# Splitting the weighted sum of gathered expert rows differently beside the attention steps

## The diff under test

The row work in the 20 attention steps of groups 1, 2 and 3 is split anew: of the two rows of each of these 60 steps TensorE adds the even one and VectorE the odd one. Elsewhere TensorE still adds three of four rows. Tables say for every row which engine owns it and how many rows of either kind come before it; the waits count by these tables. No buffer, transfer or order of steps is changed.

```diff
+def attention_pairs():
+    pairs, unit = set(), 0
+    for g in range(1, NG):
+        for stage, jobs in STAGES:
+            n = jobs * ROOMS[g][stage]
+            if stage == "head":
+                pairs.update(range(unit - 1, unit + n - 1))
+            unit += n
+    return pairs
+
+HEAD_PAIRS = attention_pairs()
+ROWS = SEQ * EXPERTS // P
+
+OWNED = [n % ROWS_A_TURN < OWN and not (n // 2 in HEAD_PAIRS and n % 2) for n in range(ROWS)]
+OWN_BEFORE = [sum(OWNED[:n]) for n in range(ROWS + 1)]
+ADDED_BEFORE = [n - OWN_BEFORE[n] for n in range(ROWS + 1)]
...
-                if m >= 0 and m % ROWS_A_TURN < OWN:
-                    pool.wait_ge(mm_set, own_rows(m + 1))
+                if m >= 0 and OWNED[m]:
+                    pool.wait_ge(mm_set, OWN_BEFORE[m + 1])
                 elif m >= 0:
-                    pool.wait_ge(ax_set, m // ROWS_A_TURN + 1)
+                    pool.wait_ge(ax_set, ADDED_BEFORE[m + 1])
...
-                            if n % ROWS_A_TURN < OWN:
-                                m = own_rows(n)
+                            if OWNED[n]:
+                                m = OWN_BEFORE[n]
...
-                        if n < 0 or n % ROWS_A_TURN >= OWN:
+                        if n < 0 or not OWNED[n]:
                             continue
-                        b, k, m = n // EXPERTS, n % EXPERTS, own_rows(n)
+                        b, k, m = n // EXPERTS, n % EXPERTS, OWN_BEFORE[n]
...
-                    if 1 <= p <= PAIRS and (2 * p - 1) % ROWS_A_TURN >= OWN:
+                    if 1 <= p <= PAIRS and not OWNED[2 * p - 1]:
                         add_row(2 * p - 1)
```

More of the change, by code:

```diff
@@ L77 @@
 ROOMS = [ROOM] + [dict((stage, n - (FEWER.get(stage, 0) if g == 1 else 0)) for stage, n in ROOM.items()) for g in range(1, NG)]
+STAGES = [("x", 1), ("xT", 2 * HB), ("c", 3), ("kr", 1), ("gc", 2), ("hx", 2), ("gb", 2), ("q", 2 * HB), ("kv", 2 * HB),
+          ("qT", 2 * HB), ("head", HH + 4), ("oT", HB), ("wo", 2 * HB), ("hT", 1), ("ca", 2 * HB), ("pT", 1), ("cb", 2 * HB),
+          ("nT", 1), ("pq", 4), ("ps", 2 * HB)]
+def attention_pairs():
[12 more added lines that the diff above has]
+ADDED_BEFORE = [n - OWN_BEFORE[n] for n in range(ROWS + 1)]
 POOL_CONSTS = 23
@@ L470, in part_gates @@
             return gate[:, b % 2, hd * TOPK:(hd + heads) * TOPK]
-        def own_rows(n):
-            return n // ROWS_A_TURN * OWN + min(n % ROWS_A_TURN, OWN)
         def take(gen, n=1):
@@ L1300, in add_sums @@
             def add_sums(b):
-                dve.wait_ge(mm_set, own_rows((b + 1) * EXPERTS))
-                dve.wait_ge(ax_set, (b + 1) * EXPERTS // ROWS_A_TURN)
+                dve.wait_ge(mm_set, OWN_BEFORE[(b + 1) * EXPERTS])
+                dve.wait_ge(ax_set, ADDED_BEFORE[(b + 1) * EXPERTS])
                 dve.tensor_tensor(acc_v[:, b % 2, :], acc_v[:, b % 2, :], acc, ALU.add).then_inc(sums_out, 1)
@@ L1324, in add_row @@
                 b = n // EXPERTS
-                if n % EXPERTS == ROWS_A_TURN - 1:
+                if ADDED_BEFORE[n] == ADDED_BEFORE[b * EXPERTS]:
                     dve.wait_ge(h_in[b % 2], 16 * (b // 2 + 1))
                 dve.wait_ge(av_set, n + 1)
-                if n >= ROWS_A_TURN:
-                    dve.wait_ge(ax_set, n // ROWS_A_TURN)
+                if ADDED_BEFORE[n]:
+                    dve.wait_ge(ax_set, ADDED_BEFORE[n])
                 dve.scalar_tensor_tensor(out=acc_v[:, b % 2, :], in0=rows[n % RR][:, D:2 * D],
```

## What the kernel has to compute

```python
def block(args):                       # one block of 128 tokens
    xb, eb, gb = args
    u_sel = jnp.take(u_experts, eb, axis=0)
    a = jax.nn.gelu(jnp.einsum('td,thkd->thk', xb, u_sel)) * gb
    v_sel = jnp.take(v_experts, eb, axis=0)
    return jnp.einsum('thk,thkd->td', a, v_sel)
```

## The kernel as it stood

| what | value |
|---|---|
| median of 3 runs | 3383.1 us (3378.64 to 3386.36) |
| profiled execution: its time / its span | 3388.06 us / 3386.2 us |
| granted TensorE clock, mean | 0.911 |
| TensorE busy | 2759.6 us (81%) |
| VectorE busy | 2181.5 us (64%) |
| ScalarE busy | 1380.2 us (41%) |
| GpSimd busy | 1213.0 us (36%) |
| HBM traffic | 368 GB/s over the span |

### Profiler output for the unedited kernel

The page is one execution under the profiler, slowest core; times in us unless marked ns, Lnnn a source line. Parts: engine busy times, 40 slices in busy tenths (PEclk is TensorE's granted clock), DMA queues, the critical chain, the costliest instruction groups (busy, mean ns, idle before and its releaser), DMA issues.

```text
span 3386.2 us, 29336 instructions
## 1 busy us (share of the span) xinstructions
PE 2759.6 (81%) x8208; PEld 1483.3 (44%) x8208; DVE 2181.5 (64%) x4716; ACT 1380.2 (41%) x3711; POOL 1213.0 (36%) x1051
## 2 busy tenths in 40 slices
PE   8988878888888799788888688798888766676666
PEld 7664545454345364453335354464335222222222
DVE  2021277786665868666775867776775877777765
ACT  1122143484533344573533333683533343333333
POOL 0000032443434444234434334334343445454443
PEclk9988988999989899899999899899998888888888
DMA  6323399999999999899999999989999999999998
GB/s 253 147 79 118 135 392 357 409 377 411 421 414 403 402 427 420 335 338 400 419 426 417 390 397 398 353 340 385 424 414 392 427 424 427 427 422 418 427 427 344
DMA packets 187458, 1247.42 MB, mean 368 GB/s; under 512 B 22048, under 2 KB 31264, under 8 KB 41376
## 3 DMA queue, kind: packets, MB, share of 16 engines
q0 software_dynamic: 147456, 1073.81, 77.4%
q1 hardware_dynamic: 36384, 154.98, 11.7%
q10 hardware_dynamic: 3456, 16.78, 1.2%
HBM read 1224.77 MB, written 20.71 MB: 368 GB/s over the span
## 4 chain that ended last, share of the span: by engine, by line
PE 40%; DMA 34%; DVE 10%; issue 6%; ACT 5%; POOL 3%; DVEq 1%; ACTq 1%; another core or an unknown queue 0%; SPq 0%; POOLq 0%
DMA rows<-in_experts,idx 27%; PE ps L921 16%; PE ps L954 8%; PE ps L940 7%; DVE rows L1319 3%; DMA wbuf<-in_w_conv 3%; POOL rows L621 3%; DVE acc_v L1330 2%; PE ps L979 2%; DMA wbuf<-in_w_o 1%; ACT L781 1%; PE ps L1113 1%; PE ps L907 1%; DMA wbuf<-in_w_ckvr 1%; PE ps L992 1%
## 5 line engine op out<-in xcount | busy, mean ns | idle before, releaser
L621 POOL DMA_INDIRECT rows<-in_experts,idx x1024 | 1209.2, 1181 | 2148.6 <-PE ps L921 1165.1
L921 PE MATMUL ps<-rows,diag 128*128 128x512 f32 x3072 | 1588.3, 658 | 347.9 <-ACT diag L674 316.5
L1319 DVE CUSTOM_DVE_ANT_0 rows<-rows,hn 128x1024 f32<-128x1024 f32 x1024 | 1236.3, 1224 | 634.5 <-DMA rows<-in_experts,idx 615.0
L921 PEld LDWEIGHTS ps<-rows,diag 128*128 128x128 f32 x3072 | 619.9, 210 | 1159.4 <-issue 597.9
L663 ACT ACTIVATE gelu<-dots 128x1 f32<-128x1 f32 x1024 | 206.6, 202 | 1379.8 <-DVE dots L1319 1355.0
L954 PE MATMUL ps<-T,wbuf 128*128 128x256 f32 x1600 | 390.4, 395 | 69.3 <-DMA wbuf<-in_w_conv 34.9
L954 PEld LDWEIGHTS ps<-T,wbuf 128*128 128x128 f32 x1600 | 312.8, 197 | 171.8 <-issue 52.4
L940 PE MATMUL ps<-wbuf,T 128*128 128x512 f32 x768 | 363.9, 613 | 20.3 <-ACT T L829 8.2
L674 ACT ACTIVATE diag<-ident,weight 128x128 f32<-128x128 f32 x768 | 308.5, 402 | 72.7 <-PE ps L921 7.6
L667 ACT ACTIVATE weight<-gelu,gate 128x1 f32<-128x1 f32 x1024 | 301.8, 295 | 75.0 <-DVE gate L1298 3.0
L1330 DVE SCALAR_TENSOR_TENSOR acc_v<-rows,weight,acc_v 128x1024 f32<-128x1024 f32 x256 | 328.0, 1281 | 1.1 <-ACT weight L667 1.1
(11 more groups left out here) (201 smaller groups left out, 1834.2 us busy)
## 6 DMA issues: line engine op xcount, KB each, us to landing
wbuf<-in_w_conv SPq DMA_DIRECT2D x24, 1024.0 KB
wbuf<-in_w_o SPq DMA_DIRECT2D x16, 1024.0 KB
wbuf<-cross_a SPq DMA_DIRECT2D x16, 1024.0 KB
wbuf<-cross_b SPq DMA_DIRECT2D x16, 1024.0 KB
wbuf<-in_w_pq SPq DMA_DIRECT2D x16, 1024.0 KB
rows<-in_experts,idx POOLq DMA_INDIRECT x1024
wbuf<-in_w_cq SPq DMA_DIRECT2D x8, 768.0 KB
wbuf<-in_w_ckvr SPq DMA_DIRECT2D x8, 576.0 KB
```

Source lines behind the costliest of these rows:

```text
L621: pool.indirect_dma_start(out=rows[n % RR][:], out_offset=None, in_=w["experts"][:, :], in_offset=bass.IndirectOffsetOnAxis(ap=idx[:, b % ...
L921: mm = pe.matmul(ps[:, 6 + half, :], diag[:, m % DIAGS, :], rows[n % RR][:, D + half * HALFC:D + (half + 1) * HALFC], start=(k == 0), stop ...
L1319: dve.tensor_tensor_reduce(out=rows[n % RR][:, 0:D], in0=rows[n % RR][:, 0:D], in1=hn[:, b % 3, :], scale=1.0, scalar=0.0, op0=ALU.mult, o ...
```

## Expected

A TensorE-ScalarE loop was taken to pace groups 2 and 3, with idle transfers bounding the gain at 34 us; 10 us each there, 2 in group 1 and 3 outside the windows make 25 us: 3358 us, between 3338 and 3380.

## Measured

Run time went down by 0.92%.

| | before | changed |
|---|---|---|
| median, 5 runs each | 3378.64 us (3368.09 to 3386.36) | 3348.32 us (3343.47 to 3351.40) |
| ratio | | 0.9908, 95% interval 0.9884 to 0.9931 |
| profiled execution: time / span | 3388.06 / 3386.2 us | 3343.47 / 3341.4 us |

The medians differ by 30 us.

The account below looks back on a forecast made before the run.

Parts of the forecast that it names:

- That the row matmuls lie on the loop: Attention of groups 2 and 3: row matmuls lie in the TensorE-ScalarE loop that paces a step; a row costs 1.7 to 2.3 us.
- The fall of a turn of four rows from 15 to 12.7 us: Attention of groups 2 and 3: one row and one diagonal less per turn, up to 17 us per group over 7.3 turns.
- That VectorE's addition fits into its idle time: Attention steps: one added 1283 ns addition per turn fits VectorE's idle time, 35.7 of 105 us before the score maxima.
- the way to a slower kernel: VectorE, busy 82.75 of 103 us in group 1, could stretch three stages some 4 us each, to 3395 us; slower: chance 0.07.
- That idle transfers bound the gain to 15 us: Group 2 attention: DMA idle share 0.14 of 110 us caps the gain at 15 us; filled only in part, 10 us.
- Equal gains in groups 2 and 3: Attention of groups 2 and 3: 10 us gained in each, under transfer bounds of 15 and 16 us.
- Little from group 1, 2 us: Group 1 attention: DMA engines already busy 0.97 of the time, 3 us idle in 103 us, so 2 us gained.
- 3 us from the attention steps outside the counted 103 to 110 us: Attention steps outside the profile windows of the three groups: 3 us more gained.
- Nothing lost later: After the attention stages: time saved isn't lost, since rows beside every stage are fixed and the end runs through rows alone.

## Looking back

### Why the prediction came out as it did

**The cause.** The change makes the kernel 30 us faster (ratio 0.9908) because it takes ten rows per group out of a loop between TensorE and ScalarE that paced the attention steps of groups 2 and 3. With TensorE's matmuls of the moved rows put back as idle work the attention of group 2 went from 119.0 to 134.9 us of the 144.2 us before, with ScalarE's diagonals put back to 124.8 us, with both put back to 144.9 us and the kernel to 1.0021 of before. About 70% of the gain is the matmuls.

**That the row matmuls lie on the loop, a row being worth 1.7 to 2.3 us on the chain of waits:** held as a mechanism, but the two groups have different prices. In group 3 two rows took 3.44 us on the chain, at a granted clock of 0.98; in group 2 they took 3.44 to 4.79 us, at 0.89. For the whole stage a moved row brought 25.2 / 10 = 2.5 us in group 2, diagonal included, and 0.96 us in group 3. The fall of a turn of four rows from 15 to 12.7 us that was worked out from group 2 came in the middle of group 3, from 14.74 to 12.81 us.

**That VectorE's addition fits into its idle time:** held in the main. In group 2 the idle time before the score maxima was 35.7 us and is 4.7 us now, and with the additions left out the three stages were only 1.5, 3.9 and 1.4 us shorter. An addition at the start of a stage doesn't fit: the first two steps got 1.2 us longer in each group, and without the additions this was gone. So the way to a slower kernel, late dot products and maxima, cost a few microseconds and not 12.

**That idle transfers bound the gain to 15 us in the 110 us of group 2 that were counted, of which 10 us would come:** this step failed. It took the idle share of the DMA engines, 0.14, as the bound. In the first eight of the ten turns, about the stretch that was counted, the time fell from 111.4 to 92.2 us, by 19.2 us. Over the whole stage the gain was 25.2 us, more than the share of the whole stage allows (0.12 x 144.2 = 17 us). While the share rose from 0.88 to 0.97, a factor of 1.10, the bytes per time rose from 324 to 385 GB/s, a factor of 1.19. By bytes, 144.2 us at 324 GB/s are 46.7 MB, which take 109 us at the 427 GB/s of the page's fullest slices: an estimated bound of 35 us, and the gain lies below it. The Trainium skill, "Perfetto Trace Analysis", section "Identifying the Most-Contended Engine", says to judge DMA by the use of HBM and not by occupancy, as 16 engines make occupancy misleading; this trace agrees, by the two factors above.

**Equal gains in groups 2 and 3:** this failed with it; 10 and 10 us were forecast, 25.2 and 9.6 us came. In group 2 the row matmuls fell from 23.2% to 2.9% of the stage's chain. Long stretches of it now run at ScalarE's own pace, 5.64 us a step with no TensorE on the chain, and 10.1% of the chain are gathers of rows (none of the larger parts before). In group 3 TensorE stays in the loop: row matmuls are still 14.4% of the changed stage's chain and the matmuls of probabilities with values 13.0% (22.5% and 11.3% before). There TensorE has more work that no moved row touches (in the changed kernel 31.2 us of these matmuls against 24.1 us in group 2, and 23.6 us of scores on old keys against 17.0 us). That this difference in work is the reason for the smaller gain is read from the traces; no run changed it by itself. That group 3 came within 0.4 us of its forecast is luck: the forecast was two thirds of a bound by transfers, whose busy share only went from 0.87 to 0.91.

**Little from group 1, 2 us:** held. It was limited by transfers, with a share of 0.97 before and 0.98 after, gathers being 22.8% and 33.8% of its chain, and took 111.7 and 110.9 us.

**3 us from the attention steps outside the counted 103 to 110 us:** too little. The last two of the ten turns of group 2 alone fell from 32.7 to 26.8 us.

**Nothing lost later:** held. The stages outside the attention differ by up to 3 us each without a change of their own, so no gain there can be told apart, and the last rows take about 730 us in both. With the split in group 2 alone the kernel was 25 us faster and that stage 22 us shorter.

The kernel gained 30 us by the medians where 25 us were forecast, and the three stages 35.6 us in the traces. The term that was sized wrong is group 2: 10 us, with part of the 3 us for the steps that weren't counted, where 25.2 us came. The rest of the distance between the predicted 3358 us and the measured 3348 us is the time of before itself: 3383.1 us was the median of three runs that the forecast started from, and 3378.64 us that of five.

### What to carry to other kernels

Look for the loop between engines that paces one stage, and move work out of it to an engine that waits on the loop, even if no engine is saturated in that stage. Size the bound that transfers set by bytes per time in the stage against the best rate that the same trace shows, not by the share of time in which DMA engines are busy. Count the whole stage, and read the price of a row in each stage by itself. After the move read the chain again: in group 2 a step of 5.64 us on the chain is now ScalarE's alone, 2.56 us of it two loads of activation tables. What fewer loads would bring wasn't tried.

### What the runs showed of the hardware

Multiplying by zero was not faster. With two matmuls of 128 x 128 by 128 x 512 per moved row put back, with zero weights and a constant tile, the median of their records in group 2 was 592 ns, and that of the real row matmuls in the same stage was 592 ns too. The means, 610 and 658 ns, differ because more of the real rows' records are slow: 13 of 80 took over 650 ns, against 2 of 40.

The two put-backs add up to less than both together: 15.9 and 5.8 us alone, 25.9 us together in group 2. Two reasons are possible and not separated. With the matmuls back TensorE and ScalarE take turns on the chain, so that a diagonal and a row stand in series. And the granted clock was 0.88 with both put back, against 0.92 with the matmuls alone, TensorE being busy for 119.3 and 112.2 us with the same instructions.
